# Matrix memory in head pairs on halves of the array, and prompt attention in key-group pairs

### Which function is being tuned?

```python
log_d = jnp.where(causal, b[..., :, None] - b[..., None, :] + ig[..., None, :], -jnp.inf)
inter = b + m[..., None]
m_t = jnp.maximum(inter, jnp.max(log_d, axis=-1))
w_carry = jnp.exp(inter - m_t)
s = jnp.einsum('bhtd,bhsd->bhts', qc, kc) * jnp.exp(log_d - m_t[..., None])
num = jnp.einsum('bhts,bhse->bhte', s, vc) + w_carry[..., None] * jnp.einsum('bhed,bhtd->bhte', C, qc)
den = jnp.sum(s, axis=-1) + w_carry * jnp.einsum('bhd,bhtd->bht', n, qc)
h = num / jnp.maximum(jnp.abs(den), jnp.exp(-m_t))[..., None]
```

```python
s = jnp.einsum('bcqgrd,bckgd->bcgrqk', q, k).astype(F32) * HEAD_DIM ** -0.5
s = s - slopes[None, None, :, :, None, None] * dist.astype(F32)[None, :, None, None]
pr = masked_softmax(s, mask[None, :, None, None])
return jnp.einsum('bcgrqk,bckgd->bcqgrd', pr, v.astype(F32))
o = g[:, :, 0] * o_cmp + g[:, :, 1] * o_slc + g[:, :, 2] * o_win
```

### What does the change do?

Only those two stages change. In the matrix memory a step is now a pair of heads with one key block (8 steps). The two score products use the two row halves of the array, into two banks (L999); the values of both heads are written one behind the other on the two column halves (L1027), and then both denominators (L1030). The limits of both heads are spread before the pair's first step into `work[0]` and `work[3]` (L991); the second pair's stand ahead of the first pair's last values. The final rows of both pairs (L980, L981) and ACT's copies of them stand ahead of all steps. The sample products of all four heads stand between the first scores and the second. The diagonal addition has one buffer per head, E and W have two per head, scaled values move to another tile, and in `finish` the small sample parts stand beside the large ones, no longer in the chain of dependent steps.

Two maxima, for both groups, follow two scalings; the negation is gone. The core of the diff, matrix memory first:

```diff
+                    for k, bank in enumerate((gemm_big[1], work[3])):
+                        pe.matmul(bank[:, :], const(f"pair{k}", MLH), emrow[:, 0:TP], start=True, stop=True)
...
                     def scores(n):
...
+                        for j in range(2):
+                            if n:
+                                pe.wait_ge(w_ready, 2 * n - 1 + j)
+                            pe.matmul(work[1 + j][:, 0:TP - P * kt], pT[head_rows[j], T_K + k, P * kt:P * kt + P],
+                                      pT[head_rows[j], T_Q + k, P * kt:TP], start=True, stop=True).then_inc(s_ready, 1)
...
+                    for n, (k, kt) in enumerate(steps):
                         if n + 1 < len(steps):
+                            if kt == QT - 1:
+                                limits(k + 1)
                             scores(n + 1)
-                        if kt == 0 and o == 0 and k:
+                        if kt == 0 and k:
                             pe.wait_ge(y_done, k)
-                        pe.wait_ge(w_ready, n + 1)
-                        w = W[:, n % 2, 0:TP - P * kt]
+                        pe.wait_ge(w_ready, 2 * n + 2)
...
+                        for j in range(2):
+                            pe.matmul(gemm_big[0][head_rows[j], P * kt:TP], tok[:, kt, TV + k, head_rows[j]],
+                                      W[:, n % 2, j, 0:TP - P * kt], **ends)
...
-            Pb = t6("Pb", [P, 4, TP])
-            PT = t6("PT", [P, 2, TP])
+            Pb = t6("Pb", [P, 2, G, TP])
+            PT = t6("PT", [P, 2, G, TP])
...
+                        for g in range(G):
+                            pe.matmul(work[2 * (m % 2) + g][:, 0:L], pT[group_rows[g], T_NQ + r, P * qt:P * qt + P],
+                                      pT[group_rows[g], (T_KS, T_KW)[br], 0:L], start=True, stop=True).then_inc(s_mm, 1)
...
+                    def top(m):
...
+                        if m >= 2:
+                            dve.wait_ge(pt_mm, 2 * m - 2)
+                        for g in range(G):
+                            dve.wait_ge(s_mm, 2 * m + g + 1)
...
+                    for m, (r, br, qt) in enumerate(pairs6):
+                        dve.wait_ge(p_exp, 2 * m + 2)
+                        c.step(dve.reciprocal(stat[:, m % 2, 3, :], stat[:, m % 2, 2, :]))
```

More of the change, by code:

```diff
@@ L881, in build @@
             samp_mm, samp_e, samp_w, qw_ready = (sem(f"ml_{n}") for n in ("samp_mm", "samp_e", "samp_w", "qw"))
-            steps = [(h, kt) for h in range(MLH) for kt in range(QT)]
+            samp_done = sem("ml_samp_done")
+            steps = [(k, kt) for k in range(2) for kt in range(QT)]
+            head_rows = [slice(0, HD), slice(HD, 2 * HD)]
+            mb_bank = (work[0], work[3])
             raw = yT[:, 4:6, :].rearrange("p k n -> p (k n)")[:, 0:1024].rearrange("p (j k a d) -> p j k a d", j=2, k=4, a=2)
@@ L992, in _ @@
-                    scores(0)
-                    for n, (h, kt) in enumerate(steps):
-                        k, o = h // 2, HD * (h % 2)
+                    for k, bank in enumerate((gemm_big[1], work[3])):
+                        pe.matmul(bank[:, :], const(f"pair{k}", MLH), emrow[:, 0:TP], start=True, stop=True)
+                        mm = pe.matmul(gemm_small[k][:, 64:64 + TS], const(f"pair{k}", MLH), emrow[:, TP:NT],
+                                       start=True, stop=True)
+                    mm.then_inc(fin_mm, 1)
@@ new lines, in limits @@
+                    def limits(k):
+                        if k:
+                            pe.wait_ge(e_ready, 2 * QT * k)
+                        for j in range(2):
+                            if k == 0 and j == 1:
+                                pe.wait_ge(em_out, 1)
+                            pe.matmul(mb_bank[j][:, 0:TP], const(f"head{2 * k + j}", MLH), mx[:, 0:TP],
+                                      start=True, stop=True).then_inc(mb_ready, 1)
+                    def scores(n):
+                        k, kt = steps[n]
+                        for j in range(2):
[3 more added lines that the diff above has]
+                                      pT[head_rows[j], T_Q + k, P * kt:TP], start=True, stop=True).then_inc(s_ready, 1)
@@ new lines, in _ @@
+                    limits(0)
+                    pe.wait_ge(samp_w, 1)
+                    scores(0)
+                    pe.wait_ge(qw_ready, 1)
+                    for h in range(MLH):
+                        k, o = h // 2, HD * (h % 2)
+                        num = gemm_small[0][o:o + HD, TS * k:TS * k + TS]
+                        den = gemm_small[1][o:o + HD, TS * k:TS * k + TS]
+                        pe.matmul(num, toks[:, TV + k, o:o + HD], Ws[:, h, :], start=True, stop=False)
+                        for b in range(NB):
+                            pe.matmul(num[:, ST * b:ST * b + ST], C0T[:, h, b, :],
+                                      qw[:, h, ST * b:ST * b + ST], start=False, stop=(b == NB - 1))
+                        pe.matmul(den, const("ones", TS)[:, 0:HD], Ws[:, h, :], start=True, stop=False)
+                        mm = pe.matmul(den, const("ones", HD)[:, 0:HD], nq[:, h, :], start=False, stop=True)
@@ L1001, in _ @@
                         ends = dict(start=(kt == 0), stop=(kt == QT - 1))
[L1002 to L1017, removed]
-                                pe.matmul(work[3][:, :], const(f"pair{k}", MLH), emrow[:, 0:TP],
-                                          start=True, stop=True).then_inc(fin_mm, 1)
-                                pe.wait_ge(e_ready, n + 1)
-                                pe.wait_ge(em_out, k) if k else None
-                                pe.wait_ge(dg_ready, h + 1)
-                                pe.matmul(gemm_small[0][:, 64:64 + TS], const(f"pair{k}", MLH), emrow[:, TP:NT],
-                                          start=True, stop=True).then_inc(fin_mm, 1)
@@ L1199, in _ @@
                             dve.tensor_copy(vws[:, :, HD], cols[0:TS, QT, 1, :]).then_inc(vw_ready, 1)
-                        if kt == QT - 1 and h % 2:
-                            finish(h // 2)
+                        if kt == QT - 1:
+                            finish(k)
                     def spread_keys(h):
```

305 lines of the change are left out of this document (144 added, 161 removed).

### Where does the old version spend its time?

The page is one execution under the profiler, slowest core; times in us unless marked ns, Lnnn a source line. Parts: engine busy times, 40 slices in busy tenths (PEclk is TensorE's granted clock), DMA queues, the critical chain, the costliest instruction groups (busy, mean ns, idle before and its releaser), DMA issues. The chain is left out here.

```text
span 1556.7 us, 25139 instructions
## 1 busy us (share of the span) xinstructions
PE 1258.7 (81%) x8795; PEld 922.2 (59%) x8795; DVE 627.5 (40%) x1811; ACT 382.8 (25%) x855; POOL 239.0 (15%) x365
## 2 busy tenths in 40 slices
PE   5799993576789956988899975897876399999990
PEld 4799981333756636777677753796674245454440
DVE  3834356434266611343444432645456312121115
ACT  2000015310045511433444432010612211111112
POOL 2000000000400042442434400000000311211113
PEclk7899996566589967999999986798989699999995
DMA  6134424301660089386878745020635356655615
GB/s 174 40 82 92 117 84 167 99 0 23 181 245 1 1 174 235 113 218 186 222 206 211 210 116 154 27 81 1 216 89 230 130 204 233 230 200 194 235 46 178
DMA packets 180839, 219.81 MB, mean 141 GB/s; under 512 B 78200, under 2 KB 150888, under 8 KB 173640
## 3 DMA queue, kind: packets, MB, share of 16 engines
q1 hardware_dynamic: 151784, 154.51, 33.0%
q0 software_dynamic: 24832, 61.94, 12.7%
q10 hardware_dynamic: 4128, 2.10, 0.8%
HBM read 219.30 MB, written 41.60 MB: 168 GB/s over the span
## 5 line engine op out<-in xcount | busy, mean ns | idle before, releaser
L2756 PE MATMUL bank<-wgu,memtok 128*128 128x512 f32 x384 | 171.3, 600 | 1.8 <-DVE memtok L2959 1.8
L2756 PEld LDWEIGHTS bank<-wgu,memtok 128*128 128x128 f32 x384 | 73.7, 193 | 94.8 <-issue 94.8
L1622 POOL DMA_DIRECT2D rawc<-in_cache_nsa_kv x128 | 75.2, 588 | 166.9 <-PE bank L1805 147.2
L1680 DVE COPY ZTs<-bank 128x512 f32<-128x512 f32 x64 | 44.1, 690 | 112.1 <-PE bank L1734 112.1
L260 PE MATMUL bank<-h_high,w_low 128*128 128x272 f32 x384 | 82.3, 297 | 7.9 <-DVE w_low L220 4.0
L2778 PE MATMUL bank<-wdn,yT 128*128 128x512 f32 x192 | 86.5, 593 | 1.5 <-DVE yT L2964 0.9
L260 PE MATMUL bank<-h_low,w_high 128*128 128x272 f32 x384 | 81.0, 293 | 0.0
L260 PE MATMUL bank<-h_high,w_high 128*128 128x272 f32 x384 | 79.9, 290 | 0.0
L2964 DVE COPY yT<-bank 128x256 f32<-128x256 f32 x24 | 10.2, 424 | 148.4 <-PE bank L2766 148.4
L260 PE MATMUL bank<-n_high,w_low 128*128 128x272 f32 x256 | 56.7, 304 | 16.4 <-DVE n_low L370 9.8
L1622 POOL DMA_DIRECT2D ring<-in_cache_nsa_kv x112 | 65.8, 587 | 14.3 <-issue 6.9
(11 more groups left out here) (579 smaller groups left out, 2445.2 us busy)
## 6 DMA issues: line engine op xcount, KB each, us to landing
kv<-in_cache_nsa_kv SPq DMA_DIRECT2D x256, 128.0 KB, 3.4
wgu<-in_exp_w_gate SPq DMA_DIRECT2D x24, 1024.0 KB, 4.8
wgu<-in_exp_w_up SPq DMA_DIRECT2D x24, 1024.0 KB, 7.0
wdn<-in_exp_w_down SPq DMA_DIRECT2D x24, 1024.0 KB, 4.9
rawc<-in_cache_nsa_kv POOLq DMA_DIRECT2D x128, 128.0 KB, 3.6
ring<-in_cache_nsa_kv POOLq DMA_DIRECT2D x112, 128.0 KB, 4.1
rows_dram<-zrow POOLq DMA_DIRECT2D x24, 512.0 KB, 15.6
ring<-in_w_in SPq DMA_DIRECT2D x44, 256.0 KB, 3.7
```

Of the source, the lines that this page charges most:

```text
L1622: return eng.dma_start(dst[64 * half:64 * half + 64, :, :, :].rearrange("p a c n -> p a (c n)"), cache[bass.ds(page, 1), :, :, kinds, :].r ...
L1680: copy(ZT[:, :, :, 8 * j:8 * j + 8], z_bank(j)[:, :].rearrange("p (u n c) -> p u c n", u=4, c=16)).then_inc(z_out[who], 1)
L2756: mm = pe.matmul(gemm_big[n % 2][:, :].rearrange("p (m f) -> p m f", m=2), XT[:, n % 2, k, :], w[:, :, k, :], start=(k == 0), stop=(k == K ...
```

### What were the times without the change?

| what | value |
|---|---|
| time, median of 3 runs | 1558.63 us (1553.68 to 1559.81) |
| the profiled execution | 1558.44 us, of which the profile's span is 1556.7 us |
| mean granted TensorE clock over the span | 0.869 of full speed |
| busy share of the span: PE, DVE, ACT, POOL | 81%, 40%, 25%, 15% |
| matrix memory, 276.8 to 387.0: PE busy, clock | 75.05 of 110.20 us, 0.64 |
| prompt attention, 408.8 to 552.2: PE busy, clock | 129.71 of 143.40 us, 0.88 |

### What was predicted before the run?

PE was taken to bound the matrix memory and the attention loop. Gains of 16 (matrix memory), 14.5 (ahead of the loop) and 25 (loop) sum to 55.5 us off 1558.44: 1503 us, range 1493 to 1524.

### What happened to the run time?

Change in run time: -3.5%.

The changed kernel takes 1500.86 us (median of 4 runs, 1500.10 to 1508.92) against 1556.29 us before (4 runs, 1553.68 to 1559.81): a ratio of 0.9653, 95% interval 0.9618 to 0.9688. The forecast was 1503 us with a range of 1493 to 1524. The gain is 55.4 us where 55.5 were forecast, but its parts are not those of the sum, and errors of both signs cancel. The profiled execution took 1508.92 us, the longest of the four.

The account below looks back on a forecast made before the run.

Parts of the forecast that it names:

- "waits for PE": Barrier ending both stages: the next stage's first instruction, on Pool, waits for PE, so time saved moves everything behind forward.
- the sample products' price: Matrix memory: sample products of all four heads at 2.37 us per head, taken as 1.2 GHz, 9.5 us in all.
- the first half: Matrix memory up to DVE's first finish: finish starts at 328.2 instead of 331.22, 3 us gained.
- the second half: Matrix memory behind the first finish: PE resumes near 338.0, second finish starts at 347 instead of 362.72.
- Ahead of the loop: Attention before the first reciprocal: small products end 12.4 us sooner, maxima hidden in DVE's waits; 14.5 us gained in all.
- The loop: Prompt attention, first to last reciprocal: 84.4 us instead of 109.4, 25 us gained, bounds 16 and 28.
- the ring: Attention loop: scaling, PE's transposes and DVE's maxima wait on each other, 2.58 us per pair, 10.3 per round.
- PE's lateness: Attention loop, longest pair: PE's values and scores need 2.1 us against a gap of 1.97, making the round 10.5.
- the start at the low clock: Attention loop: about 4.4 us at 1.2 GHz, where a PE-bound round lasts about 14.5, adds 3 us.
- (a): Loop and matrix memory: changes of form drain the array and cost twice the 0.19 us; 1517 us, chance 0.15.
- (b): Both stages: array halves don't overlap, loop gains only 4.4 us and matrix memory 2; 1544 us, chance 0.05.
- (c): Both stages: clock stays at 1.2 GHz, loop round 17.8 us; 1566 us; chance 0.04 with all else that loses.

Follow-up runs that it names:

- the three buffers: Changed kernel with three buffers of probabilities per group in the attention loop instead of two: loop 72.7 us, median 1494.23 us (4 runs).

### Why was the prediction right, and where it was not?

**What bounds.** That PE bounds the steps and the loop held, and that time saved in a stage moves all behind it held too: the compression and the rest kept their lengths to 0.2 us, the samples' attention alone did not. But the row behind "waits for PE" names Pool's own queue at the barrier, not PE, and for the matrix memory the reading is wrong: its stores set its end, and DVE's second finish stood ahead of them. Moving that finish gave 7.75 us, which a forecast by PE alone could not see.

**Matrix memory, 14.2 instead of 16.** The first finish came 1.2 us later than forecast and the second 1.9, measured from the stage's start. The step that failed is the sample products' price. I took 2.37 us as one head's price at 1.2 GHz, from 325.76 to 328.13. But the first product in that stretch took 0.30 us, as it did at 2.4 GHz at 350.05; at 1.2 it takes 0.41. The clock had changed in the middle: it was granted at 1.00 up to 326.10 and at 0.50 from 326.70 on. The real price is 2.84, 1.9 us more for four heads; other terms of the first half were 0.7 us better than priced (the terms up to the first score pair add up to 306.1, not to the 306.3 written), and the second half was 0.7 longer. There PE went on 2.36 us behind the finish, not 3.2, but its first scores and values, which I had only partly at 1.2 GHz, took 5.95 us instead of 4.7:

```profile
338.00:343.95 5.95, 5.95 (x13) 1.76 (x13) 3.66 (x9) 3.19 (x10) 0.00 (x0) 0.50 0.01 3
```

The gain of 3 us in the first half was never the change's alone: the first finish starts 52.6 us into the stage after the change, 54.4 in the profile that I priced from and 49.1 in the second one of before. What the change gains against either profile lies from the first finish to the second, 19.5 us instead of 31.5 and 34.4. Which of its parts brings that (the pairs on halves, the final rows moved ahead, the shorter finish) was not taken apart, but for the sample products, whose move brought nothing. "They are not paired, so halves bring nothing here" was right of this kernel and hid what could be had: alternated, they give 5.5 us. The finish is 0.35 us shorter, as forecast (6.95 to 6.60).

**Ahead of the loop, 14.8 instead of 14.5.** Right term by term: 0.11 us per small product, the chain of 7.06, the maxima hidden, the reciprocal behind the copy.

**The loop, 32.1 instead of 25, outside its bounds.** The mechanism was the ring I named, as the three buffers show, and its terms were mostly right: 0.19 to the scaling, then 0.82 to PE, the transposes 0.70 for the pair shown, wait included. Three sizes were off. First, two maxima were priced at 0.98 us by their mean duration; from the first one's start to the reciprocal they take 1.23 for 512 columns and 0.83 on average, because each starts before the last one's row ends, as the scalings do, for which I had allowed. That is 0.6 us per round, and accounts for a round of 10.0 instead of 10.5 to 0.1 us: 3.5 us over seven rounds. PE's lateness, 0.2 us in the sum, is there: behind the score pair of 512 columns it reaches its transposes at 443.36, when even the second scaling had ended (442.54 and 0.74 later). What that costs was not measured by itself. Second, the start at the low clock cost 1 us (a first round of 11.05), not 3:

```profile
409.01:415.00 5.99, 5.85 (x20) 2.19 (x20) 3.55 (x14) 2.66 (x9) 0.00 (x0) 0.63 1.05 407
```

A clock of 0.63 over 5.99 us makes some 4.4 us at 1.2 GHz, as long as forecast, and PE was the bound there as forecast; but 4.4 us of a round of 14.5 are 0.3 of a round, which at 10.5 takes 3.2. So the forecast's own figures give 1.2 us, and its 3 was a slip. Third, the last pairs need 6.3 us where I counted three quarters of a round, 7.9 with its late pair.

**The rest, 0 forecast.** This is the step that hid the others: the stages gained 60.8 us up to the attention's end, 5 more than forecast, and the samples' attention gave 11.2 back in this execution. By the means of all profiles in which a stage was not edited, the two stages gain 13.4 and 45.4 us, 58.8 in all; the median gains 55.4, and no profile shows where a run at the median lost the difference. So the agreement to 0.1 us is luck: a total that agrees does not show that the sum was right.

**The rivals.** (a) A change of form costs no more than priced, between the full array and halves too: eight transposes' records take 1.04 us to the next start, four take 0.59, so a record 0.11 and the change 0.14. The Trainium skill (TensorEngine Tiling (Array Packing), Key Properties) says that changing the tiling mode drains the engine; these rows agree with that at a price of 0.14 us, and its threat to the sum is gone. (b) The halves overlap: 1.06 us for a pair of 512 columns, and pulling the values apart costs time. (c) The clock was 0.97 in the loop, and 1.00 from 415 us to its end, although PE waits 1.21 us in a round.

### What carries over to other kernels?

When two streams of half-array products are paired, PE stops being the bound sooner than its own work says; look next at how many buffers lie between the engines of the ring, and price its members from start to start and not by their durations. Before a duration goes into a sum as "at the low clock", look at whether its first and its last instruction ran at the same clock. Behind the last product of a stage, put first what the stores wait for: moving one finish behind the state update brought more (7.75 us) than moving the sample products did (0.06, far less than the 0.7 by which that stage varies). And take a second profile of the kernel before: a gain of 2 us in a stretch means nothing where that stretch alone varies by 5.

### What did the runs show of the hardware?

Products of 4 columns on two column halves overlap as large ones do: 32 records in 1.87 us, 16 in 1.86. Value products overlap on two halves even when eight records stand as four and four (0.59 us in either order), but no longer fully as six and six (1.07 instead of 0.80) or eight and eight (1.51 instead of 1.02). In the stretch of sample products the granted clock was 0.52 of full speed though PE was busy without a break, directly behind a stretch at 1.00. After PE had stood idle for 9.02 us in the matrix memory, the clock was 0.50 for the next 5.95; pauses of 1.21 us, once in each round of the attention loop, left it at 1.00.
